# Feed-forward products of a diffusion layer on eight cores: float32, or three products of float32r parts

## The diff under test

Weights, `h2` and the products are split into a high part (rounded to float32r by ACT) and a low part (the rest, subtracted by POOL for gate and up, by DVE for down). Each float32 product becomes three float32r products: high by high, high by low, low by high. The two middle taps of the convolution, which read PSUM with a scale, move from DVE to ACT. The feed-forward units get a ring of 18 slots; low parts are written over the raw weights, and high parts have 8 slots of their own.

```diff
+HI_SLOTS = 8
+FRING = 18
...
-    h2u = put("h2u", [P, KT, W8])
+    h2s = put("h2s", [P, KT, 2, W10], F32R)
...
+    h2us = put("h2us", [P, KT, 2, W8], F32R)
...
+    prods = put("prods", [P, 3, 2, W8], F32R)
...
+    fraw = [place(f"fraw{k}", [P, D], F32, o) for k, o in enumerate(FFN_AT)]
+    flow = [place(f"flow{k}", [P, D], F32R, o) for k, o in enumerate(FFN_AT)]
+    fhigh = [place(f"fhigh{k}", [P, D], F32R, o) for k, o in enumerate(HIGH_AT)]
...
         @block.sync
...
-            for u in range(U_OUT, U_OUT + SLOTS):
+            for u in range(U_OUT, U_FFN + 4):
                 load(u)
...
-            for u in range(U_OUT + SLOTS, N_UNITS):
+            sp.wait_ge(s["out"], 2 * TT_)
+            for u in range(U_FFN + 4, N_UNITS):
                 load(u)
...
         @block.gpsimd
...
+            def ffn_low(i):
+                pool.wait_ge(s["fh_ready"], i + 1)
+                gp.tensor_tensor(flow[i % FRING][:], fraw[i % FRING][:], fhigh[i % HI_SLOTS][:].bitcast(F32),
+                                 ALU.subtract).then_inc(s["fl_pool"], 1)
+
+            for i in LOW_POOL[:6]:
+                ffn_low(i)
+            pool.wait_ge(s["high_done"], 1)
+            gp.tensor_tensor(h2s[:, 0:4, 1, :], h2[:, 0:4, :], h2s[:, 0:4, 0, :].bitcast(F32), ALU.subtract).then_inc(s["h2l_ready"], 1)
+            for i in LOW_POOL[6:]:
+                ffn_low(i)
...
         @block.scalar
...
+            def ffn_high(i):
+                landed(act, U_FFN + i)
+                if i >= HI_SLOTS:
+                    act.wait_ge(s["blk_done"], U_FFN + i - HI_SLOTS + 1)
+                A(fhigh[i % HI_SLOTS][:], fraw[i % FRING][:], ACT.Copy).then_inc(s["fh_ready"], 1)
...
+            def product_high(f):
+                act.wait_ge(s["prod_done"], f + 1)
+                if f >= 3:
+                    act.wait_ge(s["blk_done"], U_FFN + FFN.index(("down", f - 3)) + 1)
+                A(prods[:, f % 3, 0, :], prod[:, f % 3, :], ACT.Copy).then_inc(s["high_done"], 1)
+
+            ahead = 6
             for f in range(FB):
+                tap(f)
+                want = min(len(FFN), FFN.index(("gate", f)) + HI_SLOTS)
+                for i in range(ahead, want):
+                    ffn_high(i)
+                ahead = want
                 gelu(f)
+                if f:
+                    product_high(f - 1)
+            product_high(FB - 1)
...
         @block.vector
...
+            for f in range(FB + 1):
+                if f < FB:
+                    conv9(f)
                 if f:
                     product(f - 1)
-            product(FB - 1)
+                    down_low(f - 1)
+                    product_low(f - 1)
...
         @block.tensor
...
+            def split_step(out, i, k, pair, opens, closes):
+
+                high = fhigh[i % HI_SLOTS][:, k * P:k * P + P]
+                M(out, high, pair[:, 0, :], start=opens, stop=False, skip_group_check=True)
+                M(out, high, pair[:, 1, :], start=False, stop=False, skip_group_check=True)
+                return M(out, flow[i % FRING][:, k * P:k * P + P], pair[:, 0, :], start=False, stop=closes, skip_group_check=True)
+
             def mixer_unit(i, kind, f):
-                u = U_FFN + i
-                landed(pe, u)
                 if kind == "down":
                     pe.wait_ge(s["p_done"], f + 1)
                     for b in range(KT):
 
-                        last = M(ps[:, b // 3, W8 * (b % 3):W8 * (b % 3) + W8], block_of(u, b), prod[:, f % 3, :],
-                                 start=(f == 0 and b % 3 == 0), stop=(f == FB - 1), skip_group_check=True)
+                        last = split_step(ps[:, b // 3, W8 * (b % 3):W8 * (b % 3) + W8], i, b, prods[:, f % 3],
+                                          f == 0 and b % 3 == 0, f == FB - 1)
                 else:
-                    bank, src, ready = (3 + f % 2, h2, "h2_ready") if kind == "gate" else (5 + f % 2, h2u, "h2u_ready")
+                    pe.wait_ge(s["fl_pool"], LOW_POOL.index(i) + 1)
+                    bank, src, ready = (3 + f % 2, h2s, "h2l_ready") if kind == "gate" else (5 + f % 2, h2us, "h2u_ready")
                     if f >= 2:
-                        pe.wait_ge(s["conv9_done" if kind == "gate" else "p_done"], f - 1)
+                        pe.wait_ge(s["conv9_done" if kind == "gate" else "prod_done"], f - 1)
                     for k in range(KT):
                         if f == 0 and k % 4 == 0:
                             pe.wait_ge(s[ready], k // 4 + 1)
-                        last = M(ps[:, bank, 0:src.shape[2]], block_of(u, k), src[:, k, :], start=(k == 0), stop=(k == KT - 1))
+                        last = split_step(ps[:, bank, 0:src.shape[3]], i, k, src[:, k], k == 0, k == KT - 1)
                 last.then_inc(s["blk_done"], 1)
```

More of the change, by code:

```diff
@@ L79 @@
 N_UNITS = U_FFN + len(FFN)
+HI_SLOTS = 8
+FRING = 18
+LANDED_FIRST = ["x_in0", "x_in1", "x_in2", "x_in3", "xw_in", "cst_in"]
+LOW_POOL = [i for i, (k, _) in enumerate(FFN) if k != "down"]
 K_TOKENS = {(4, 6): 0, (4, 7): 1, (5, 0): 2, (5, 1): 3, (5, 2): 4, (5, 3): 5, (5, 4): 6, (5, 5): 7, (5, 6): 8}
@@ L175, in build @@
     biases = place("biases", [P, 16])
+    RAW_AT = at[0]
     raw = place("raw", [P, RAW, D])
@@ L217, in build @@
     XN = [put(f"XN{g}", [P, Q, Q]) for g in range(3)]
+    XN_END = Z + 4608
     gbL = [put(f"gbL{k}", [P, 2 * H, CH]) for k in range(2)] + [place("gbL2", [P, 2 * H, CH], F32, Z + 8192 + 2048)]
@@ L282, in build @@
     wX = place("wX", [P, 4, D], F32, Z + 12288)
+    FREE_LATE = [blk(12) - 4096 * k for k in (3, 2, 1)] + [XN_END, 200576, 204672, 208768, 222528]
+    FFN_AT = [RAW_AT + 4096 * k for k in range(4)] + FREE_LATE[:6] \
+        + [RAW_AT + 16384 + 8192 * (k % 2) + 4096 * (1 - k // 2) for k in range(4)] + [Z + 12288 + 4096 * k for k in range(4)]
+    HIGH_AT = FREE_LATE[6:] + [blk(16) + 12128 + 4096 * k for k in range(6)]
     put = in_turn(blk(0), blk(12))
     h2 = put("h2", [P, KT, W10])
-    h2u = put("h2u", [P, KT, W8])
+    h2s = put("h2s", [P, KT, 2, W10], F32R)
     fa = put("fa", [P, 3, W8])
+    X2 = put("X2", [P, KT, W8])
+    h2us = put("h2us", [P, KT, 2, W8], F32R)
     prod = put("prod", [P, 3, W8])
-    X2 = put("X2", [P, KT, W8])
     sq3 = put("sq3", [P, KT, W8])
+    prods = put("prods", [P, 3, 2, W8], F32R)
     rstd3 = put("rstd3", [P, W8])
+    assert blk(12) - 3 * 4096 >= blk(0) + 43008
+    fraw = [place(f"fraw{k}", [P, D], F32, o) for k, o in enumerate(FFN_AT)]
+    flow = [place(f"flow{k}", [P, D], F32R, o) for k, o in enumerate(FFN_AT)]
+    fhigh = [place(f"fhigh{k}", [P, D], F32R, o) for k, o in enumerate(HIGH_AT)]
     ps = nc.alloc_psum_tensor("ps", [P, 8, 512], F32)
@@ L308, in build @@
              "gelu_done p_done y_ready y_sent dve_step pool_step win_exp gwin_out st_out s0_in sum_squared "
-             "x_done").split()
+             "x_done fh_ready fl_pool tap_done high_done h2l_ready prod_done").split()
     loaded = "kv_in lz_in".split()
-    steps = "ke vnew tt_off tt_low y_val tt_diag z_copy state vb ks qs ty ds out zz tt21".split()
+    steps = "ke vnew tt_off tt_low y_val tt_diag z_copy state vb ks ty ds out zz tt21".split()
     s = {n: nc.alloc_semaphore(n) for n in names + steps + [f"{n}_{d}" for n in loaded for d in range(2)]}
-    unit_in = [nc.alloc_semaphore(f"unit_in{k}") for k in range(SLOTS)]
+    unit_in = [nc.alloc_semaphore(f"unit_in{k}") for k in range(SLOTS)] + [s[n] for n in LANDED_FIRST]
     ada_in = [nc.alloc_semaphore(f"ada_in{k}") for k in range(ARAW)]
@@ L347, in slot @@
             return u % RAW if i < RAW else i
-        return (4 + u - U_OUT) % SLOTS
+        if u < U_FFN:
+            return (4 + u - U_OUT) % SLOTS
+        return FFN_SLOTS[(u - U_FFN) % FRING]
     SLOT_AT = [raw[:, k, :] for k in range(RAW)] + [wF[k % 2][:, 1 - k // 2, :] for k in range(4)] \
-        + [wX[:, k, :] for k in range(4)]
+        + [wX[:, k, :] for k in range(4)] + [fraw[4 + k][:] for k in range(6)]
+    FFN_SLOTS = list(range(4)) + list(range(SLOTS, SLOTS + 6)) + list(range(4, SLOTS))
     def landing(u):
-        return SLOT_AT[slot(u)]
+        return SLOT_AT[slot(u)] if u < U_FFN else fraw[(u - U_FFN) % FRING][:]
     def before(u):
@@ L360, in landed @@
     def landed(eng, u):
-        eng.wait_ge(unit_in[slot(u)], 16 * sum(slot(v) == slot(u) for v in range(u + 1)))
+        eng.wait_ge(unit_in[slot(u)], 16 * (sum(slot(v) == slot(u) for v in range(u + 1)) + (slot(u) >= SLOTS)))
     def ada_slot(a):
@@ L1073, in _ @@
                 A(sq2[:, b, :], X1[:, b, :], ACT.Square).then_inc(s["sum_squared"], 1)
+                if b < 6:
+                    ffn_high(b)
             A(qSq[0:1, 0, 0:1], biases[0:1, 0:1], ACT.Ln)
@@ L1085, in _, with tap @@
                 act.wait_ge(s["h2_ready"], k + 1)
-                A(h2u[:, c, 0:L8], h2[:, c, ROWS:ROWS + L8], ACT.Copy)
-                A(h2u[:, c, L8:W8], h2[:, c, L10 + 1:L10 + 1 + C8], ACT.Copy).then_inc(s["h2u_ready"], 1)
```

(59 more changed lines are left out.)

## The computation

```python
def conv_glu(h, row_len, w_up, ffn_conv_w, w_down):
    u, gt = jnp.split(h @ w_up, 2, axis=-1)
    gt = grid_conv3x3(gt, ffn_conv_w, row_len)
    return (jax.nn.gelu(gt) * u) @ w_down
# block(): h = rmsnorm(x, norm2_w) * (1 + scale2) + shift2
#          x = x + gate2 * conv_glu(h, ...);  then the final rmsnorm
```

## The kernel as it stood

| what | value |
|---|---|
| time, median of 3 runs | 677.62 us |
| profiled execution, slowest core: its span | 674.0 us (cores 668.7 to 674.0) |
| PE busy | 586.7 us (87%), 4510 matmuls and as many weight loads |
| DVE / ACT / POOL busy | 409.8 / 189.5 / 183.0 us |
| feed-forward stage | about 492 to 661 us |
| POOL busy from 480 us on | 0 |
| DMA share, GB/s, 580 to 630 us | 0.66, 205 |
| weight unit, high part by ACT (L761, 128x1024) | 1050 ns |
| weight unit, low part by POOL (L613) / by DVE (L1182) | 2437 ns / 1218 ns |
| float32r matmul of 384 columns (L1650, L1652), duration | 338 ns median of those with wL, new one every 0.18 us |

### Profiler output for the unedited kernel

One profiled execution on the slowest core, in us unless ns is written; L12 is line 12 of the kernel. 1 busy time (PEld: TensorE's weight loads), 2 busy tenths in 40 slices (PEclk: granted clock), 3 DMA queues, 4 the chain that ended last, 5 costly groups with the idle time before them and its releaser, 6 DMA issues.

```text
span 674.0 us, 11329 instructions; the slowest of 8 cores (668.7 to 674.0 us)
## 1 busy us (share of the span) xinstructions
PE 586.7 (87%) x4510; PEld 542.1 (80%) x4510; DVE 409.8 (61%) x919; ACT 189.5 (28%) x411; POOL 183.0 (27%) x213
## 2 busy tenths in 40 slices
PE   0579899789597799769999998988879999999994
PEld 0358899789597799769778785778879999999993
DVE  2277568456868689961678886922374554445543
ACT  3643441345221432212334333343320000000003
POOL 0100147102845215498503999300000000000000
PEclk9979899899786688756789997969978888888888
DMA  8979010222544566911566766392736666666401
GB/s 245 326 201 290 34 60 10 92 104 55 115 107 127 163 204 190 297 34 63 146 203 230 251 251 208 112 318 85 248 107 207 202 207 211 204 206 209 136 1 35
DMA packets 55112, 109.43 MB, mean 162 GB/s; under 512 B 19340, under 2 KB 31188, under 8 KB 54548
## 3 DMA queue, kind: packets, MB, share of 16 engines
q1 hardware_dynamic: 52468, 103.99, 49.8%
q10 hardware_dynamic: 2592, 4.72, 1.8%
HBM read 101.64 MB, written 7.05 MB: 161 GB/s over the span
## 4 chain that ended last, share of the span: by engine, by line
PE 56%; DVE 22%; POOL 6%; ACT 6%; SPq 4%; issue 3%; DMA 3%; ACTq 0%; DVEq 0%
PE ps L2027 17%; PE ps L2018 8%; DVE acc L1208 5%; PE ps L1650 5%; PE ps L1777 5%; PE ps L1861 4%; DMA araw<-wts 3%; POOL lanes_late L726 3%; POOL ptmp L723 3%; DVE ptmp L1331 3%; SPq L479 3%; PE ps L1958 3%; DVE lanes L1334 3%; PE ps L1652 2%; DVE acc L1206 2%
## 5 line engine op out<-in xcount | busy, mean ns | idle before, releaser
L1650 PE MATMUL ps<-hH,wH 128*128 128x384 f32 x216 | 78.7, 364 | 2.4 <-ACT zp L857 2.4
L1652 PE MATMUL ps<-hL,wH 128*128 128x384 f32 x216 | 76.2, 353 | 0.0
L1543 DVE SCALAR_TENSOR_TENSOR fa<-ps,cst,fa 128x120 f32<-128x120 f32 (+1 forms) x176 | 60.7, 345 | 6.2
L613 POOL TENSOR_TENSOR wL<-raw,wH 128x1024 fp32r<-128x1024 f32 x8 | 19.5, 2437 | 134.9 <-ACT wH L761 134.9
L1650 PE MATMUL ps<-hH,wL 128*128 128x384 f32 x216 | 52.5, 353 | 0.0
L1536 DVE TENSOR_SCALAR fa<-ps,cst 128x128 f32<-128x128 f32 x22 | 7.7, 351 | 73.0 <-PE ps L2027 73.0
L1777 PE MATMUL ps<-uW,raw 128*128 128x212 f32 (+1 forms) x192 | 49.5, 432 | 1.6 <-ACT zp L857 1.6
L1091 ACT ACTIVATE fa<-fa 128x144 f32<-128x144 f32 x22 | 7.1, 323 | 152.4 <-DVE fa L1543 152.4
L1777 PEld LDWEIGHTS ps<-uW,raw 128*128 128x128 f32 x192 | 45.8, 261 | 2.7 <-issue 2.1
L723 POOL TENSOR_TENSOR ptmp<-XT,lanes_late 128x31 f32<-128x31 f32 (+15 forms) x62 | 36.2, 584 | 39.0 <-DVE lanes_late L1324 34.3
L1650 PEld LDWEIGHTS ps<-hH,wH 128*128 128x128 f32 x216 | 43.1, 200 | 4.4 <-issue 4.3
(11 more groups left out here) (304 smaller groups left out, 1307.7 us busy)
## 6 DMA issues: line engine op xcount, KB each, us to landing
raw<-wts SPq DMA_DIRECT2D x61, 512.0 KB, 4.5
wF<-wts SPq DMA_DIRECT2D x50, 512.0 KB, 4.8
wX<-wts SPq DMA_DIRECT2D x24, 512.0 KB, 4.4
kv<-tok_d SPq DMA_DIRECT2D x18, 512.0 KB, 5.8
araw<-wts SPq DMA_DIRECT2D x16, 512.0 KB, 10.2
X<-xT SPq DMA_DIRECT2D x4, 1152.0 KB, 13.1
tok_d<-stage ACTq DMA_DIRECT2D x18, 256.0 KB, 2.8
gbA<-grow_d SPq DMA_DIRECT2D x18, 128.0 KB, 5.0
```

The costliest lines, as they stand in the source:

```text
L1543: last = V.scalar_tensor_tensor(out, lat[:, dx:dx + COLS, rows_in], w(dy, dx), out, ALU.mult, ALU.add)
L1650: last = M(bank3(side, n), lhs, hH[k][:, c], start=(k == 0 and not lo), stop=bool(lo and k == KT - 1))
L1652: M(bank3(side, n), lhs, hL[k][:, c], start=False, stop=False)
```

## Forecast, written ahead of the run

TensorE was to bound the feed-forward stage, now by weight loads: 0.8 us more a step, 17 us over 22 steps, plus 3 to 5 us of splitting, gave 698 us, range 678 to 734.

## Timing with the edit

Change in run time: +26.1%.

The changed kernel takes 853.55 us (851.8 to 854.81) against 676.8 us for the kernel before (674.78 to 678.86): a ratio of 1.261, 95% interval 1.2562 to 1.2657. It is slower by 177 us, outside the forecast range. Some executions run a few per cent longer with a lower granted clock on one die; the times in this document leave them out.

The account below looks back on a forecast made before the run.

Parts of the forecast that it names:

- Weight loads set the pace: Feed-forward stage on TensorE: 72 pairs a step, each about 112 ns of weight load at full clock, moving passes hidden.
- I take mostly full clock: Feed-forward stage: granted clock mostly 1.00, as in the float32r stage at 110 us; with some losses 8.4 us a step.
- 0.81 throughout (730 us): Whole feed-forward stage at clock 0.81: 9.8 us a step, kernel about 730 us.
- 8.4 us a block foreseen: Feed-forward step: 72 load-bound pairs, 8.1 us at full clock, taken as 8.4 us with some losses.
- 7.64 us of a block at 0.81: Feed-forward stage before the change: 7.64 us from gate to gate, TensorE busy throughout, at granted clock 0.81.
- 0.8 us a block: Feed-forward stage: each of 22 steps takes 0.8 us more after the change, 17 us in all.
- Splitting ahead of the first gate, 3 to 5 us: Splitting h2 ahead of the first gate and the last product ahead of the last down adds 3 to 5 us.
- about 5.4 us a step: DVE's work in a feed-forward step, with the added 1218 ns subtraction; it stays beneath TensorE's time.
- 636 us: Rival: float32r loads go by faster, DVE sets the step, 47 us less, some 5 back; faster by over 1% 0.18.
- the 5.5 foreseen: In the rival with faster float32r loads, pairs fall to their columns and DVE sets 5.5 us a feed-forward step.

## Looking back

### Why the prediction was wrong

**The main cause.** The changed kernel's feed-forward stage ran wholly at a granted clock of 0.50 (1.2 GHz). Ahead of the first gate TensorE stood idle for 3.2 us and, after two matmuls, for 8.1 us; the clock fell to half in the one or the other, and the stream of short float32r pairs that followed never brought it back in 338 us. With dummy matmuls in both idle stretches, and nothing else changed, the same kernel took 688.2 us instead of 846.7 on the same chip. Of the about 202 us by which it was slower than the kernel before there (645 us), the clock made 158.5 and the rest of the change 43. By estimate the 43 are 37 us of bare weight loads (22 blocks of 8.0 us against 6.3 for covered float32 pairs at the same clock) and 7 us by which the stage starts later.

**Weight loads set the pace: right.** The prediction said that with three one-pass products in place of one float32 product the load of 128 weight columns, about 112 ns at full clock, would hide the moving columns. Measured: 213 ns a pair at half clock for 144 and 178 columns alike, 111 ns at 1.00, or 256 and 267 cycles. With half of each load left out a pair of 178 columns took 148 to 150 ns at half clock, its moving columns. The kernel before had 48 pairs of two passes a block; these hid the loads. The Trainium skill, "TensorE: Matmul & The Clock Gate", section "LDWEIGHTS (loading the stationary operand)", gives about P/1.2 ns for P weight columns, by estimate 107 ns for 128. The 111 ns spacing at full clock agrees; the 213 ns at half clock is twice that.

**"I take mostly full clock": the step that failed.** It was argued from another float32r stage of the kernel before, whose matmuls stream 384 columns and cover their loads. The feed-forward stream is another one, and it started from a lower clock: 0.50 at the first gate, and 0.50 in every window to the end of the stage. The trace of the kernel before told of the danger: it enters the stage at 0.50 after its own idle stretch of 5 us, and the change puts a split of `h2` on top of that. The forecast had considered 0.81 throughout (730 us) as its worst case, and not 0.50. The arithmetic of the other case was near: 8.4 us a block foreseen, 8.0 measured at clock 1.00; 698 us foreseen, 684 and 688 measured for the kernels whose clock came up. That nearness is in part luck, for those chips run the kernel before 32 us faster than in the first comparison. As a difference the forecast was 21 us and the measured one 39 and 43: it set a block at full clock against the 7.64 us of a block at 0.81, and so got 0.8 us a block where the same clock on both sides gives 1.7 (8.0 against 6.3).

**What keeps the clock down is not simply the stream.** My first explanation after the result was that a stream bound by its weight loads takes the clock down. It fell: with 256 columns in the first ten units only, the clock rose to 1.00 within the first 5 us and the narrow stream behind them stayed at 1.00 to the end (684.4 us). The same instructions have two lasting clocks, and what TensorE did before them decides which. The idle stretch alone does not decide it either: after the same 8.1 us, at 0.50, one float32 product in place of the three, in the changed kernel, brought the clock to 1.00 within 5 us, and so did float32r products of 256 columns; those with half loads rose to 0.81 on two cores and 1.00 on six. The float32 pairs of the kernel before, after 5 us idle, left 0.50 (stage entered at 492 us) for 1.00 (from 496 us) before settling at 0.81. The stream of 144 and 178 columns behind full loads, entered at 0.50, did not rise, though the trace has TensorE at 100% busy. The Trainium skill, same page, section "What's actually happening", says that "the default state is throttled, and activity releases the throttle"; the traces agree with the default, 0.50 after each of these idle stretches, but the 338 us of this stream's activity did not release it. Why this one stream does not stays open; no run here measured that.

**Splitting ahead of the first gate, 3 to 5 us: 6.8.** The split of `h2` (an ACT copy of 0.80 us, a GpSimd subtraction of 2.18) was as foreseen, and with it 3.5 us more pass between the last sum of squares and the first gate. The other 3.3 us came from two small DVE operations of 0.30 and 0.23 us that took 2.37 and 2.31 us while GpSimd subtracted weights.

**DVE "about 5.4 us a step": too low.** At clock 1.00 it was busy 75 of 80 us, 7.5 us of each 8.0. The subtraction of a product's low part took 2.46 us instead of 0.29 and that of the down weights 1.97 instead of 1.22, both while GpSimd subtracted. This cost nothing while TensorE was slower, but the "636 us" named as the strongest way to a faster kernel was out of reach: with half of each load left out, and with it the load floor, the kernel took 645.6 us, no less than the kernel before, with DVE setting 6.2 to 6.4 us a block instead of the 5.5 foreseen. Keeping all splitting but multiplying once in float32 took 655 and 662 us, again at DVE's pace (6.6 us a block), so the splitting by itself costs 10 to 17 us.

### What to carry to other kernels

Compare each short matmul's moving columns with its weight load, in cycles: splitting a two-pass product of 144 to 178 columns into more one-pass products trades hidden loads for bare ones, and 72 bare loads cost more than 48 covered ones (8.0 us a block at full clock against 6.3 with one float32 product in the same kernel, before DVE held it up). Before a load-bound stream, look at the granted clock it starts with: if TensorE idles ahead of it, the clock it falls to may be the clock of the whole stage, and filler matmuls in the idle stretches (here 72 pairs, 158.5 us gained) or wide units first are the cheap test. A busy share of 100% says neither that the columns flow nor that the clock is up; read the spacing of the starts and the clock beside it.

### What the runs showed of the hardware

A float32r weight load of 128 columns lasts as long as a float32 one (192 ns against 190 to 195 at clock 1.00, 333 both at 0.50) and allows one pair per 111 and 213 ns.

DVE operations with SBUF operands waited for a running GpSimd operation. DVE and then GpSimd, in the changed kernel:

```profile
651.39 0.29 DVE L1625 TENSOR_TENSOR prod<-fa,ps 128x144 f32<-128x144 f32 x1
651.60 1.97 DVE L1630 TENSOR_TENSOR flow<-fraw,fhigh 128x1024 fp32r<-128x1024 f32 x1
653.49 2.46 DVE L1635 TENSOR_TENSOR prods<-prod,prods 128x144 fp32r<-128x144 f32 x1
```

```profile
650.12 5.67 POOL L776 TENSOR_TENSOR flow<-fraw,fhigh 128x1024 fp32r<-128x1024 f32 x2 [9.69 <-ACT fhigh L1044]
```

The 128x144 subtraction ends at 655.95 us (653.49 and 2.46), just after GpSimd's two at 655.79 (650.12 and 5.67). The product that reads PSUM (0.29 us) ran beside GpSimd unhindered. In the run with one float32 product the same small subtraction took 0.29 us when GpSimd had finished. Each of the two engines also lengthened the other: a GpSimd subtraction took 2.37 us as a rule, and up to 3.36 where a DVE subtraction was running. The Trainium skill, "SBUF — State Buffer", section "Terms", has a port pair that the two share, held for a full instruction; these rows agree.

The chips differ: the kernel before took 677 us on the first, with mean granted clocks of 0.84 to 0.88, and 645 us on the two others, with 0.91 to 0.94. On one of those the float32 products of the feed-forward stage ran at 1.00 (the run with one float32 product), where the first chip's trace has 0.81 on all eight; the run with half loads had 0.81 there on two cores of one die and 1.00 on the other six. The changed kernel, at 0.50 through the stage, took nearly the same on both chips where it ran (853.6 and 846.7 us).
